# Other dealing of the modulation tiles, and 14 of 22 convolution pairs as seven half products

**Profile.** How to read it: one execution, slowest core, us unless ns; L and a number is a source line. 1 busy time by engine, 2 the same in 40 slices (tenths; PEclk the granted TensorE clock), 3 DMA queues, 4 the chain that set the end, 5 groups by cost and what they waited for, 6 DMA issues and landing times.

```text
span 2466.3 us, 42496 instructions
## 1 busy us (share of the span) xinstructions
PE 2373.9 (96%) x16568; PEld 2069.2 (84%) x16568; DVE 1730.8 (70%) x3578; ACT 543.2 (22%) x1394; POOL 119.8 (5%) x216
## 2 busy tenths in 40 slices
PE   7998999998899999999999899999999999999997
PEld 4466999654579998999999589999789998999997
DVE  4755887347658876667996459977848986666873
ACT  2232010125421102203211322212322212203210
POOL 0000001000000000000110001111001110000000
PEclk9999999999999999999999999999999999999999
DMA  6223556631136566446876158864227875344442
GB/s 244 105 103 133 200 210 249 221 114 35 47 111 227 203 245 221 147 162 207 298 263 249 51 182 290 305 256 168 98 103 293 300 279 197 144 164 144 157 160 69
DMA packets 122372, 453.59 MB, mean 184 GB/s; under 512 B 13776, under 2 KB 13904, under 8 KB 121680
## 3 DMA queue, kind: packets, MB, share of 16 engines
q1 hardware_dynamic: 92880, 338.24, 38.5%
q0 software_dynamic: 29312, 112.80, 12.8%
HBM read 449.93 MB, written 1.05 MB: 183 GB/s over the span
## 4 chain that ended last, share of the span: by engine, by line
PE 77%; DVE 15%; ACT 3%; issue 3%; DMA 2%; DVEq 0%; SPq 0%; POOL 0%; ACTq 0%
PE pair L587 49%; PE bank L587 27%; DVE adat L2000 3%; DMA adat<-adaw_dram 2%; DVE arena L1944 1%; DVE att_s L1857 1%; DVE arena L1728 1%; DVE arena L1946 1%; DVE arena L1852 1%; DVE arena L1734 1%; DVE arena L1732 1%; ACT arena L1319 1%; DVE arena L1730 1%; DVE rstd L1629 1%; PE bank L924 1%
## 5 line engine op out<-in xcount | busy, mean ns | idle before, releaser
L587 PE MATMUL pair<-h,ring 128*128 128x256 f32 (+1 forms) x2992 | 537.3, 337 | 8.6 <-issue 4.9
L587 PEld LDWEIGHTS pair<-h,ring 128*128 128x128 f32 x2992 | 476.4, 191 | 55.5 <-issue 6.3
L587 PE MATMUL bank<-arena 128*128 128x128 f32 (+3 forms) x3064 | 365.6, 281 | 23.7 <-ACT arena L1331 17.8
L587 PEld LDWEIGHTS bank<-arena 128*128 128x128 f32 (+2 forms) x3064 | 338.2, 186 | 57.8 <-ACT arena L1331 26.2
L587 PE MATMUL pair<-arena 128*128 128x128 f32 (+5 forms) x2986 | 351.8, 283 | 5.9 <-ACT arena L1303 3.6
L587 PE MATMUL pair<-arena,ring 128*128 128x128 f32 (+1 forms) x2424 | 345.1, 300 | 5.8 <-issue 3.4
L587 PEld LDWEIGHTS pair<-arena 128*128 128x128 f32 (+3 forms) x2986 | 315.6, 186 | 35.0 <-issue 21.4
L587 PEld LDWEIGHTS pair<-arena,ring 128*128 128x128 f32 x2424 | 320.5, 193 | 24.3 <-issue 4.8
L2000 DVE CUSTOM_DVE_ANT_0 adat<-adat,crow,cols 128x1024 f32<-128x1024 f32 x192 | 244.3, 1278 | 53.5 <-DMA adat<-adaw_dram 53.5
L587 PE MATMUL pair<-ring,h 128*128 128x512 f32 (+2 forms) x672 | 264.1, 548 | 4.2 <-DVE h L1632 3.0
L587 PE MATMUL bank<-arena,ring 128*128 128x128 f32 x2004 | 239.6, 275 | 1.5 <-DVE arena L2377 1.4
(11 more groups left out here) (243 smaller groups left out, 2245.4 us busy)
## 6 DMA issues: line engine op xcount, KB each, us to landing
ring<-stream_dram SPq DMA_DIRECT2D x638, 512.0 KB, 4.5
adat<-adaw_dram POOLq DMA_DIRECT2D x192, 512.0 KB, 5.0
arena<-gmrows_dram POOLq DMA_DIRECT2D x2, 2560.0 KB, 11.4
arena<-cmpw_dram POOLq DMA_DIRECT2D x1, 2112.0 KB, 9.3
x<-x_in_dram SPq DMA_DIRECT2D x2, 512.0 KB, 4.7
arena<-mem_in_dram SPq DMA_DIRECT2D x1, 1024.0 KB, 12.3
arena<-gmws_dram POOLq DMA_DIRECT2D x2, 512.0 KB, 13.4
out_dram<-h POOLq DMA_DIRECT2D x2, 512.0 KB, 3.9
```

The costliest lines, as they stand in the source:

```text
L587: return nc.tensor.matmul(out, lhsT, rhs, start=start, stop=stop)
```

**Timings so far.**

| what | before |
|---|---|
| median of 3 runs | 2487.12 us (2471.37 to 2488.51) |
| profiled execution, its own time | 2468.17 us |
| its span | 2466.3 us |
| PE (TensorE) busy | 2373.9 us, 96% |
| DVE (VectorE) busy | 1730.8 us, 70% |
| ACT (ScalarE) busy | 543.2 us, 22% |
| modulation tiles on DVE | 192, 1278 ns each, 244.3 us |
| DVE idle ahead of a modulation tile, until its DMA | 53.5 us |
| mean granted TensorE clock | 0.994 |
| DMA | 453.59 MB, 184 GB/s |

**Reference program.**

```python
def second_block(x, c, ...):
    c_act = jax.nn.silu(c)
    for i in range(4):
        mod = c_act @ ada_w[i] + ada_b[i]            # 1024 -> 6 * 1024
        sh1, sc1, g1, sh2, sc2, g2 = jnp.split(mod, 6, axis=-1)
        h = modulate(rmsnorm(x, mix_norm_g[i]), sh1, sc1)
        y = gmlp_mixer(...) or mla_mixer(...) or hgrn2_mixer(...)   # by i % 3
        x = x + (1.0 + g1)[:, None, :] * y
        h = modulate(rmsnorm(x, ffn_norm_g[i]), sh2, sc2)
        x = x + (1.0 + g2)[:, None, :] * conv_ffn(h, ...)
    return rmsnorm(x, final_g)

def conv_ffn(h, w_up, conv_w, conv_b, w_down):       # w_up 1024 x 5632, conv_w 3 x 5632
    a = h @ w_up
    pad = jnp.pad(a, ((0, 0), (2, 0), (0, 0)))
    y = conv_b
    for j in range(3):
        y = y + conv_w[j] * pad[:, j:j + S, :]
    gate, val = jnp.split(y, 2, axis=-1)
    return (jax.nn.silu(gate) * val) @ w_down
```

**Patch.** Two lists of steps and the places of the modulation tiles change; no arithmetic is added beside the pairs. The steps done as seven half products are now 14 of 22 in every convolution layer (before: 9, 9, 9 and 13). Inside `conv` of the layers 0, 1 and 2 the modulation tiles go from 36 each to 12, 11 and 14: two in each step of 1, 5, 9, 13 and 17, beside those of `ADA_CUP`. The tiles taken out are done in the attention output projections `ab_out` and `nsa_out`, at the memory queries, in the panels and the output projection of the first gated MLP, ahead of the latent queries, and in the output projections of MLA and HGRN. The tile order and GpSimd's order of issue follow.

```diff
--- before.py
+++ after.py
@@ -159,8 +159,15 @@
 PANEL = [5, 6, 7, 3]
 GM_PAIRED = range(4, 14, 2)
 SPARE = 3
-SEVEN = {f"cup{i}": range(2, 19, 2) for i in range(LAYERS2 - 1)}
-SEVEN[f"cup{LAYERS2 - 1}"] = [t for t in range(2, 21) if t % 3 != 1]
+SEVEN = {f"cup{i}": [t for t in range(2, 20) if t % 4 != 1] for i in range(LAYERS2)}
+ADA_OUT, ADA_Q, ADA_QN = (1, 1, 2, 2, 1, 1), (2, 4), 4
+ADA_FFN, ADA_MEM = 24, sum(ADA_OUT) + sum(ADA_Q)
+ADA_PANEL, ADA_MIXED, ADA_DOWN = (4, 3, 4), (1, 1, 1, 1, 1, 1, 2, 2, 2), (1, 1, 1, 1, 1, 2, 2, 2, 1)
+ADA_CUP = [(3, 11), (3,), (3, 7, 11, 15)]
+ADA_LAYER = [10 + len(c) + sum(ADA_DOWN) for c in ADA_CUP]
+ADA_LAYER[0] += sum(ADA_PANEL) + sum(ADA_MIXED)
+ADA_LAYER[1] += ADA_QN + sum(ADA_OUT)
+ADA_LAYER[2] += sum(ADA_OUT)
 KBLOCK = 4
 PLAN, FREER, TILES, USED, BANK_WAITS = make_plan()
 SLABS = -(-TILES // SLAB)
@@ -548,30 +555,36 @@
             pool.wait_ge(sem("rows_used0"), 1)
             rows(2, "memk0", rows(1, "memq0", 0))
             pool.wait_ge(sem("rows_in"), 48)
+            ada_tiles(0, ADA_MEM + ADA_RING)
             pool.wait_ge(sem("rows_used1"), 1)
             rows(4, "kcmp", rows(3, "nsa", 0))
             pool.wait_ge(sem("rows_in"), 80)
-            ada_tiles(0, ADA_T // 2 + ADA_RING)
+            done = ADA_MEM + ADA_RING
+            ada_tiles(done, done + ADA_FFN)
+            done += ADA_FFN
             pool.wait_ge(sem("hid_free"), 1)
             pool.dma_start(view(HID, 2 * CMP_LEN * HD + 2 * HD), cmpw_d).then_inc(sem("cmpw_in"), 16)
             pool.wait_ge(sem("cmpw_in"), 16)
             pool.wait_ge(sem("rows_used2"), 1)
             rows(6, "memk1", rows(5, "memq1", 0))
             pool.wait_ge(sem("rows_in"), 112)
+            ada_tiles(done, done + ADA_MEM)
+            done += ADA_MEM
             pool.wait_ge(sem("rows_used3"), 1)
             rows(7, "mla", 0)
             pool.wait_ge(sem("rows_in"), 128)
             gm_rows(0)
-            ada_tiles(ADA_T // 2 + ADA_RING, 3 * ADA_T + ADA_RING)
+            ada_tiles(done, done + ADA_FFN + ADA_LAYER[0] + ADA_LAYER[1])
+            done += ADA_FFN + ADA_LAYER[0] + ADA_LAYER[1]
             pool.wait_ge(sem("h_done"), H_DONE["mix2_2"] + TT * DK)
             nc.gpsimd.memset(view(2048 * 4, 4096), 0.0)
             nc.gpsimd.memset(hg_K2[:, :, :], 0.0)
             nc.gpsimd.memset(hg_a[:, 0:2, :, :], 0.0).then_inc(sem("hg_zero"), 1)
             pool.wait_ge(sem("freed_dve"), FREER[PLAN["hg_q"].g0 + PLAN["hg_q"].groups - 1][1])
             nc.gpsimd.memset(hg_Q2[:, :, :], 0.0).then_inc(sem("hg_zero"), 1)
-            ada_tiles(3 * ADA_T + ADA_RING, 3 * ADA_T + 3 * ADA_RING)
+            ada_tiles(done, done + sum(ADA_OUT))
             gm_rows(1)
-            ada_tiles(3 * ADA_T + 3 * ADA_RING, LAYERS2 * ADA_T)
+            ada_tiles(done + sum(ADA_OUT), LAYERS2 * ADA_T)
             pool.wait_ge(sem("gm_in"), 64)
             for i in range(TT):
                 pool.wait_ge(sem("out_ready"), i + 1)
@@ -1965,14 +1978,12 @@
                     if t in paired:
                         e = high[:, list(paired).index(t) % 2]
                         combined(paired[t], e).then_inc(sem("freed_dve"), 1)
-                        if i + 1 < LAYERS2:
-                            ada_tile()
                     for w in range(2):
                         if t in paired:
                             taps(t, w, e[:, 2 * w:2 * w + 2, :].rearrange("p a q -> p (a q)"), "pair_tapped")
                         else:
                             taps(t, w, banks[USED[lin.at[t + FT * w]][0]], "freed_dve")
-                            if t and t < FT - 1 and i + 1 < LAYERS2:
+                            if t in (1, 5, 9, 13, 17) and i + 1 < LAYERS2:
                                 ada_tile()
                     if t == 0:
                         dve.wait_ge(sem("h_done"), H_DONE[f"ffn2_{i}"] + TT * DK)
@@ -1980,7 +1991,7 @@
                         up_weights()
                     if t >= 1:
                         gated(t - 1)
-                    if t in (3, 7, 11, 15, 19) and i + 1 < LAYERS2:
+                    if i + 1 < LAYERS2 and t in ADA_CUP[i]:
                         ada_tile()
                 gated(FT - 1)
                 for _ in range(4):
@@ -2042,7 +2053,9 @@
                 dve.wait_ge(sem("rows_in"), 16 * (3 if i == 0 else 7))
                 part(f"memk{i}", 0, k0, stat[:, 1, 0:TT * MEM_HEADS], "memk_sums", "memk_root", "memk_normed")
                 out()
-                evacuate(f"memq{i}", lambda t, c, w: tm[:, t, 1024 + c:1024 + c + w])
+                between = ada_tiles(ADA_Q)
+                between(0)
+                evacuate(f"memq{i}", lambda t, c, w: tm[:, t, 1024 + c:1024 + c + w], lambda n: n or between(1))
                 part(f"memq{i}", 1024, q0, stat[:, 2, 0:TT * MEM_HEADS], "memq_sums", "memq_root", "memq_normed")
                 dve.wait_ge(sem("memq_normed"), i + 1)
                 V.engine_nop().then_inc(sem("rows_used1" if i == 0 else "rows_used3"), 1)
@@ -2200,7 +2213,7 @@
                         link(V.tensor_tensor(selmask, selmask, causal, ALU.add))
 
                 attention(U_MOBA[0], U_DSA[1], top_round)
-                memory(0, lambda: residual("ab_out", "mem0", col("norm_mem0", 0, DK)))
+                memory(0, lambda: residual("ab_out", "mem0", col("norm_mem0", 0, DK), None, ada_tiles(ADA_OUT)))
                 up_tiles(0, lambda: mem_source(1))
                 residual("down0", "mix1", col("norm_mix1", 0, DK), None, ada_tiles((2, 1, 1, 2, 1, 1, 2, 2, 1)), low)
                 V.engine_nop().then_inc(sem("hid_free"), 1)
@@ -2282,7 +2295,7 @@
                 for t in range(TT):
                     link(V.tensor_scalar(gv[:, t, :, 0], gv[:, t, :, 0], const("cmpvalid")[:, t:t + 1], None, ALU.mult))
                 attention(U_NSA[0][0], U_NSA[2][1])
-                memory(1, lambda: residual("nsa_out", "mem1", col("norm_mem1", 0, DK)))
+                memory(1, lambda: residual("nsa_out", "mem1", col("norm_mem1", 0, DK), None, ada_tiles(ADA_OUT)))
                 V.engine_nop().then_inc(sem("gm_free"), 1)
                 up_tiles(1)
                 down1_ada = ada_tiles((2, 1, 1, 2, 1, 1, 2, 2, 1))
@@ -2330,7 +2343,9 @@
                         link(V.tensor_tensor(gm_ws, gm_ws, const("tri").unsqueeze(1).broadcast_to(
                             [P, GM_GROUPS, P]), ALU.mult))
                         panel_weights(1)
+                        between = ada_tiles(ADA_PANEL if i == 0 else (0, 0, 0))
                         for u, (_, g) in enumerate(lin.panels):
+                            between(u)
                             panel_out(u, g)
                             if u == 0:
                                 panel_weights(2)
@@ -2400,7 +2415,7 @@
                         mixed_sums(2)
                         down_weights(f"gm_out{i}")
                         down_weights(f"gm_out{i}")
-                        residual(f"gm_out{i}", f"ffn2_{i}", gain, gate, None, high)
+                        residual(f"gm_out{i}", f"ffn2_{i}", gain, gate, ada_tiles(ADA_MIXED) if i == 0 else None, high)
                     elif i % 3 == 1:
                         lin = PLAN["mla_a"]
                         sums = stat[:, 1, 0:2 * TT]
@@ -2432,13 +2447,14 @@
                             ins = V.tensor_copy(dupr[:, t, :].rearrange("p (a d) -> p a d", a=2),
                                                 tm[:, t, 384:448].unsqueeze(1).broadcast_to([P, 2, MLA_ROPE]))
                         ins.then_inc(sem("mla_kr"), 1)
+                        ada_tiles((ADA_QN,))(0)
                         evacuate("mla_qr", lambda t, c, w: tm[:, t, 512 + c:512 + c + w])
                         dve.wait_ge(sem("freed_dve"), FREER[PLAN["mla_qr"].g0 + 1][1])
                         rotate(tm[:, :, 512:1024], MLA_HEADS, MLA_ROPE, MLA_ROPE, 12, view(PB, 1024))
                         V.engine_nop().then_inc(sem("mla_rope"), 1)
                         evacuate("mla_v", lambda t, c, w: tm[:, t, 1024 + c:1024 + c + w])
                         attention(*U_MLA)
-                        residual("mla_o", f"ffn2_{i}", gain, gate)
+                        residual("mla_o", f"ffn2_{i}", gain, gate, ada_tiles(ADA_OUT))
                     else:
 
                         dve.wait_ge(sem("h_done"), H_DONE[f"mix2_{i}"] + TT * DK)
@@ -2608,12 +2624,12 @@
                         heads_scale(1)
                         heads_gated(0)
                         heads_gated(1)
-                        residual("hg_o", f"ffn2_{i}", gain, gate)
+                        residual("hg_o", f"ffn2_{i}", gain, gate, ada_tiles(ADA_OUT))
                     gate = fin[:, 1, 0:DK]
                     if i == 2:
                         V.engine_nop().then_inc(sem("gm_free"), 1)
                     conv(i)
-                    down_ada = ada_tiles((1, 1, 1, 1, 1, 2, 2, 2, 1))
+                    down_ada = ada_tiles(ADA_DOWN)
 
                     def down_between(n):
```

**Forecast.** TensorE was taken to bound the convolution stages, with VectorE having little to spare. 2487.1 us less 10.6 saved, plus 4 to 6 for lag and moved tiles, gave about 2481; predicted 2480 us, range 2465 to 2494.

**After the run.** Change in run time: +0.82%.

| what | before | after |
|---|---|---|
| median of 13 runs | 2471.75 us (2465.38 to 2488.51) | 2494.43 us (2491.01 to 2498.95) |
| ratio to before | | 1.0082, 95% interval 1.0062 to 1.0102 |
| profiled execution, span | 2466.3 us | 2490.4 us |
| PE busy | 2373.9 us | 2372.0 us |
| DVE busy | 1730.8 us | 1795.8 us |

The median of before is lower here than the 2487.12 us of its first three runs; the change costs 22.7 us against it. These are the lines of the page after for the span, the busy times, and the modulation tiles (columns as in the page before; line 2011 is the line 2000 of before).

The account below looks back on a forecast made before the run.

Parts of the forecast that it names:

- another course: Convolution layers 0 to 2: without slack they run at VectorE's pace, 17 us together; with 2 us at the queries, 2496 us.
- The saving per pair: Convolution steps: a plain step takes 6.91 us, a pair 6.25 us; sixteen conversions at 0.66 us save 10.6 us.
- that VectorE may lag by some 4 us in a layer before TensorE waits: Convolutions: weights and banks two pairs deep; TensorE loses nothing in layers 1 and 3, about 1 us in 0, 3 in 2.
- VectorE's work in steps 2 to 19: Convolutions: 14 pairs, 4 plain steps with two tiles each, plus one to four tiles: 119 to 123 us against TensorE's 115.
- VectorE's pace included its waits: Convolution pairs: 7.08 us from combination to next step, including a 0.73 us ScalarE wait that tiles filled and nothing fills now.
- 1 to 2 us for the moved tiles: Memory and latent queries: 1 to 2 us allowed; elsewhere moved tiles stand where TensorE's products outlast VectorE's work.

**Why the prediction was wrong.**

The forecast was a gain of 6 us, from 2487.1 us (the median of the first three runs) to 2481, with 2494 as the upper end of the range (a saving of 10.6 us in TensorE's products, less 4 to 6 us for VectorE's lag and the moved tiles). The change cost 22.7 us: 2471.75 us before, 2494.43 us after, ratio 1.0082 (1.0062 to 1.0102). The main cause is VectorE, through which TensorE had to wait at two kinds of places: in the convolutions, which missed their saving and lost 8.3 us more, and where the modulation tiles had been moved, which cost 14.5 us net, 12.1 of them in the first gated MLP. The prediction also named another course, a time of 2496 us; that this is near the measured one is luck of the base: it meant 9 us more than before, counted from a median 15 us too high.

- **The saving per pair was right.** It was put at 0.66 us a step from the chain's 6.91 us for a plain step and 6.25 us for a pair. The convolution of layer 3, with one pair more and no tiles, got 0.7 us shorter; and with the tiles inside the convolutions cut to 64 of 1024 columns, so that VectorE kept up, the layers 0 to 2, with five pairs more each, got 3.3, 3.6 and 4.5 us shorter than before.
- **The step that failed first: that VectorE may lag by some 4 us in a layer before TensorE waits.** VectorE's work in steps 2 to 19 was estimated well (119 to 123 us against 115 us for TensorE; the same rates give 113 us from the combination of the first pair to that of the last in layer 0, and 113.0 were measured), and then this slack was taken off, leaving 1, 0 and 3 us of loss in the layers 0 to 2. Against a saving of 3.3 us each the three layers lost 6.3, 4.8 and 7.8 us, 18.9 us together. Almost none of this slack was there. In the changed kernel TensorE started step 8 only when VectorE had combined step 6, so where pairs follow one another a combination may end 6.25 us after TensorE has finished its step; but already that of the first pair started 3.6 us after and took 1.55 us, which leaves about 1.1 us as an estimate. 2.9 of the 3.6 us were there in the kernels in which VectorE kept up, for four sums of weights that stand ahead of the combination; in steps 0 and 1 VectorE forms the sums of the activations and of two pairs' weights, which were left out of the count. In layers 1 and 2 the mean granted clock also fell, to 0.66 in 5 us and to 0.72 in 12 us around a wait; its share of their loss was not separated. The other course that the prediction named for these layers, 17 us if the lag has no slack, is what they did. With the new pairs but the tiles left in the convolutions each of these layers took 20 to 21 us more, about the full 21 us of VectorE work added (an estimate).
- **VectorE's pace included its waits, as the prediction said.** A modulation tile behind a pair's combination had filled VectorE's 0.73 us wait for ScalarE; after, that wait stood behind all 14 pairs of layer 0, 11.0 us with one of step 1. The prediction counted it in VectorE's length and put nothing against it. With ten of the tiles of each layer put back behind a combination, the same number of tiles and pairs in every layer, the kernel took 2479.35 us instead of 2494.43, and the convolutions of layers 0 to 2 were 3.3, 3.6 and 2.3 us shorter than before. Where ten instructions per layer stand was worth 15 us.
- **The second step that failed: 1 to 2 us for the moved tiles.** The stages with moved tiles cost 14.5 us net. The prediction compared the length of VectorE's work with TensorE's products at each place and left out where the tile comes from. The ring holds three tiles, and a slot is filled again only after its tile has been used. In the panels of the first gated MLP the fourth tile of a burst found VectorE idle for 5.79 us; the panel's banks were read that much later, TensorE waited 6.38 us, and ran part of the next products at its lower clock (mean 0.76 of 2.4 GHz in that window). With the tiles of this stage cut to 64 columns the wait of VectorE was still 5.80 us and the stage still 5.0 us longer than before; 7.1 of its 12.1 us went. So refill and work both count, and the prediction had neither at this place, which it did not single out at all. At the places that it did name, the stages of the two groups of memory queries got 2.0 us longer each and that of the latent queries 0.7 us.
- **Separating the two halves.** With the new places and the old pairs the kernel took 2483.88 us (ratio 1.0051), with no loss in the convolutions. With at most three tiles ahead of a panel, and two more in the down projection ahead of it, the first gated MLP got 6.2 us better and the stage of that down projection 6.0 us worse: 2494.11 us, no change. So that down projection had no room for two more tiles. Whether a ring of four would end these waits was not tried.

The Trainium skill's page "TensorE: Matmul & The Clock Gate" (section "HAM oscillation — how this bites in real kernels") says that waits for data between bursts of products let the clock fall back to half. The wait of 6.38 us at the panel, with 0.76 as mean clock around it and 5.60 us instead of 3.72 us for the same 16 instructions, agrees.

**What to carry to other kernels.**

Before work is moved onto an engine that "has time", take the engine's serial length in that stage, with its waits and with the first steps of the stage, and not its busy share: VectorE was busy for 80% of the convolution stage of layer 0 and set its pace. Work that fills a wait is cheaper there than elsewhere on an engine that sets the pace (0.73 us for each tile here); look for such waits first, and put the work that can be moved there. A burst of tiles from a ring runs without waiting for as many tiles as the ring has slots; the next one can wait for a refill (5.79 us here), and so does whatever stands behind it on that engine.

**What the runs showed of the hardware.**

The refill of a tile of 512 KB took a median of 5.1 us over the whole changed kernel, and 7.4 us (3.4 to 8.7) in the panels of the first gated MLP, where up to three tiles are fetched within 2.4 us and the weight stream runs beside them. The answer for the tiles of that window:

```profile
DMA to landing us min/median/max: 3.4/7.4/8.7
```

The Trainium skill's page "DMA: Bandwidth & Descriptors" (section "Anatomy of one DMA — SWDGE (gpsimd) path") gives a fit of 2.0 us plus the bytes at 436 GB/s, which as an estimate makes 3.2 us for 512 KB. The 3.4 us of the fastest tile here agree; the median is more than twice that, so in such bursts the measured 7.4 us is the number to plan this ring by. The weight stream alone does not explain it: in the convolution of layer 0 before, where all transfers together moved 281 GB/s and the tiles were fetched further apart, their median was 4.7 us. What the burst and what the stream adds was not separated.
